# Channel sums and sums of squares of a layer norm, formed on GpSimd ahead of two matmuls

**Profiler page.** The page is one execution under the profiler, slowest core; times in us unless marked ns, Lnnn a source line. Parts: engine busy times, 40 slices in busy tenths (PEclk is TensorE's granted clock), DMA queues, the critical chain, the costliest instruction groups (busy, mean ns, idle before and its releaser), DMA issues.

```text
span 2048.5 us, 33431 instructions; the slowest of 8 cores (2041.0 to 2048.5 us)
## 1 busy us (share of the span) xinstructions
PE 1991.8 (97%) x10784; PEld 981.7 (48%) x10784; DVE 1296.9 (63%) x1871; ACT 985.2 (48%) x1856; POOL 146.8 (7%) x231
## 2 busy tenths in 40 slices
PE   4999999999999999999999999999899999999998
PEld 3554555455544555544445555554444444444443
DVE  3446656665545556668888878788565575566563
ACT  4342343134101111159988888888753344345331
POOL 1100000000231222000000000000000000000000
PEclk9999999999999999999999999999999999999999
DMA  9986775575396796561124121215744433443333
GB/s 217 201 224 198 199 214 161 168 202 178 96 227 163 205 228 200 184 151 62 37 86 116 52 73 52 88 47 123 169 183 166 183 147 142 185 163 147 147 127 139
DMA packets 81063, 309.68 MB, mean 151 GB/s; under 512 B 8192, under 2 KB 42112, under 8 KB 56960
## 3 DMA queue, kind: packets, MB, share of 16 engines
q1 hardware_dynamic: 75136, 269.79, 40.6%
q0 software_dynamic: 5760, 37.75, 11.2%
HBM read 242.63 MB, written 102.50 MB: 168 GB/s over the span
## 4 chain that ended last, share of the span: by engine, by line
PE 93%; DVE 2%; DMA 2%; issue 1%; ACT 1%; POOL 0%; DVEq 0%; SPq 0%; POOLq 0%; ACTq 0%
PE bank L916 55%; PE bank L1017 22%; PE bank L1004 5%; PE bank L925 3%; PE bank L963 2%; PE bank L971 2%; PE bank L953 2%; DMA ws<-wsl 1%; PE bank L944 1%; PE bank L943 1%; PE bank L991 1%; PE bank L992 1%; DMA hx_d<-S 1%; DVE mx L1411 1%; DMA xin<-xs 0%
## 5 line engine op out<-in xcount | busy, mean ns | idle before, releaser
L916 PE MATMUL bank<-hT,ws 128*128 128x512 bf16 x5376 | 1199.8, 381 | 15.0 <-DVE ag L1390 6.8
L916 PEld LDWEIGHTS bank<-hT,ws 128*128 128x128 bf16 x5376 | 523.6, 98 | 631.1 <-issue 26.8
L1122 ACT ACTIVATE th<-bank 128x512 f32<-128x512 f32 x200 | 116.0, 580 | 574.5 <-PE bank L916 547.0
L1017 PE MATMUL bank<-ws,mixC 128*128 128x512 bf16 x1024 | 241.9, 379 | 0.4 <-DVE mixC L1493 0.4
L1017 PE MATMUL bank<-ws,mixM 128*128 128x512 bf16 x1024 | 241.9, 379 | 0.0
L1191 ACT ACTIVATE junk<-r 128x512 bf16<-128x512 f32 x128 | 79.9, 624 | 284.6 <-DVE r L1504 257.3
L1504 DVE TENSOR_TENSOR r<-r,bank 128x512 f32<-128x512 f32 x128 | 86.9, 683 | 128.7 <-PE bank L1017 127.8
L1017 PEld LDWEIGHTS bank<-ws,mixC 128*128 128x128 bf16 x1024 | 100.1, 98 | 121.4 <-issue 0.9
L1017 PEld LDWEIGHTS bank<-ws,mixM 128*128 128x128 bf16 x1024 | 100.2, 98 | 120.8
L1133 ACT ACTIVATE P<-sc,nm 128x385 bf16<-128x385 f32 x256 | 154.8, 609 | 2.6 <-DVE nm L1413 1.1
L1346 DVE STREAM_TRANSPOSE S<-hst 128x512 bf16<-128x512 bf16 (+1 forms) x64 | 153.2, 2393 | 0.8
(11 more groups left out here) (109 smaller groups left out, 1855.9 us busy)
## 6 DMA issues: line engine op xcount, KB each, us to landing
xin<-xs SPq DMA_DIRECT2D x32, 1024.0 KB, 10.1
ws<-wsl POOLq DMA_DIRECT2D x32, 1024.0 KB, 15.6
hT<-ht_d SPq DMA_DIRECT2D x16, 2048.0 KB, 14.9
r<-xs SPq DMA_DIRECT2D x32, 1024.0 KB, 4.9
y<-r SPq DMA_DIRECT2D x31, 1024.0 KB, 3.8
ht_d<-hT SPq DMA_DIRECT2D x8, 2048.0 KB, 7.2
xn_d<-xn SPq DMA_DIRECT2D x24, 512.0 KB, 6.2
xt<-xn_d SPq DMA_DIRECT2D x96, 128.0 KB, 4.0
```

Source lines behind the costliest of these rows:

```text
L916: ins = e.matmul(pb[:, 0:n], lhsT=w3[:, k, col:col + 128], rhs=src[:, k, t0:t0 + n], start=(k == 0), stop=(k == 15))
L1017: ins = e.matmul(pb[:, :], lhsT=(mixC, mixM)[kh][j % 2][:, k, blk * 128:blk * 128 + 128], rhs=w8[:, k, :], start=(kh == 0 and k == 0), sto ...
L1122: e.activation(out=t[:, 0:n], in_=banks[bank_of[key]][:, c0:c0 + n], func=AF.Tanh, scale=0.5).then_inc(done, 1)
```

**Starting point.**

- time, median of 3 runs: 2050.74 us (2049.48 to 2052.69)
- span of the profiled execution, slowest core: 2048.5 us
- spans of the 8 cores: 2041.0 to 2048.5 us
- granted TensorE clock, mean of each core: 0.997 to 0.998
- TensorE (PE) busy: 1991.8 us (97%)
- VectorE (DVE) busy: 1296.9 us (63%)
- ScalarE (ACT) busy: 985.2 us (48%)
- GpSimd (POOL) busy: 146.8 us (7%)
- share of TensorE in the chain that ended last: 93%

**Computes.**

```python
def layer_norm(x, g, b):
    mu = jnp.mean(xf, axis=-1, keepdims=True)
    xc = xf - mu
    var = jnp.mean(xc * xc, axis=-1, keepdims=True)
    y = xc * lax.rsqrt(var + LN_EPS) * g + b

def conformer_conv(...):
    ...
    h = jax.nn.silu(layer_norm(h, ln_g, ln_b))
    return h @ w_pw

# conv_out = conformer_conv(...) * silu(c_gate)
# y = rms_norm(x + concat([conv_out, attn_out]) @ w_out, final_norm_g)
```

**Patch.** For tiles 2 to 7 the 16 statistics matmuls are replaced by two. ScalarE squares the 8 chunks into a tile of their own, two tiles ahead (at f = 6 and f = 7 of tile j - 2, four chunks each). GpSimd adds the 8 chunks and the 8 squares up in f32, 14 adds of 128 x 512 per tile, in three portions behind its powers of tile j - 2; the last add of each writes bf16. TensorE multiplies the two sums with the matrix of 1/1024 after f = 3 of tile j - 1. The load of a tile's chunks is issued one tile sooner. Tiles 0 and 1 keep the old form.

```diff
+SUMMED = 2
+SUM_FILL = 3
...
+        sqs = at("sqs", Z + 66560, [128, 8, 512], BF16)
+        acch = at("acch", Z + 57344, [128, 512], F32)
+        accq = at("accq", Z + 59392, [128, 512], F32)
+        sumh = at("sumh", Z + 61440, [128, 512], BF16)
+        sumq = at("sumq", Z + 62464, [128, 512], BF16)
...
+        def stats_before(j):
+            return 8 * min(j, SUMMED) + max(j - SUMMED, 0)
...
# SyncE
                     if j == 0 and f == 2:
+                        load_hc(2)
                         load_r(2)
...
                     if j > 0 and f == 0:
-                        load_hc(j + 1)
+                        load_hc(j + 2)
...
# GpSimd
+            def chunk_sums(j, cs):
+                h = hc[j % 2]
+                for c in cs:
+                    m = 7 * (j - SUMMED) + c - 1
+                    if c == 1:
+                        e.wait_ge(hc_in[j % 2], 16 * (j // 2 + 1))
+                        e.wait_ge(hc_sq_done, 8 * j + 8)
+                    if c == 7 and j > SUMMED:
+                        e.wait_ge(stat_done, stats_before(j))
+                    e.wait_ge(sumh_done, m)
+                    e.tensor_tensor(out=(acch if c < 7 else sumh)[:, :], in0=h[:, 0, :] if c == 1 else acch[:, :], in1=h[:, c, :], op=ALU.add).then_inc(sumh_done, 1)
+                    e.wait_ge(sumq_done, m)
+                    e.tensor_tensor(out=(accq if c < 7 else sumq)[:, :], in0=sqs[:, 0, :] if c == 1 else accq[:, :], in1=sqs[:, c, :], op=ALU.add).then_inc(sumq_done, 1)
             for n in range(32):
                 e.wait_ge(fin_ms, n + 1)
                 e.tensor_tensor(out=ssq2[:, n % 4:n % 4 + 1], in0=ssq2[:, n % 4:n % 4 + 1], in1=mhalf[:, 0:1], op=ALU.pow).then_inc(fin_pow, 1)
+                j, q = n // 4 + 2, n % 4
+                if n == 0:
...
+                if SUMMED <= j < NT and q < 3:
+                    chunk_sums(j, ((1, 2), (3, 4), (5, 6, 7))[q])
...
# TensorE
+            def summed_statistics(j):
+                claim(("s1", j))
+                claim(("s2", j))
+                e.wait_ge(sumh_done, 7 * (j - SUMMED + 1))
+                e.wait_ge(sumq_done, 7 * (j - SUMMED + 1))
+                e.matmul(banks[bank_of[("s1", j)]][:, :], lhsT=onesln[:, :], rhs=sumh[:, :], start=True, stop=True)
+                e.matmul(banks[bank_of[("s2", j)]][:, :], lhsT=onesln[:, :], rhs=sumq[:, :], start=True, stop=True).then_inc(stat_done, 1)
...
                     output(j, f)
-                    if f < 4 and j + 1 < NT:
+                    if f < 4 and j + 1 < SUMMED:
                         statistics(j + 1, (2 * f, 2 * f + 1))
+                    if f == SUM_FILL and SUMMED <= j + 1 < NT:
+                        summed_statistics(j + 1)
...
# ScalarE
+            def chunk_squares(j, chunks):
+                for c in chunks:
...
+                    e.activation(out=sqs[:, c, :], in_=hc[j % 2][:, c, :], func=AF.Square).then_inc(hc_sq_done, 1)
...
-                if j + 1 < NT:
+                if j + 1 < SUMMED:
                     squares(j + 1, (0, 1))
                 for f in range(16):
                     final_square(j, f)
+                    if f < 3 and j + 1 < SUMMED:
+                        squares(j + 1, (2 * f + 2, 2 * f + 3))
+                    if f in (6, 7) and SUMMED <= j + 2 < NT:
+                        chunk_squares(j + 2, range(4 * (f - 6), 4 * (f - 6) + 4))
                     if j + 1 < NT:
-                        if f < 3:
-                            squares(j + 1, (2 * f + 2, 2 * f + 3))
                         if f == 3:
                             inverse_deviation(j + 1)
                         if 4 <= f <= 11:
...
# VectorE
-                e.wait_ge(stat_done, 8 * j + 8)
+                e.wait_ge(stat_done, stats_before(j + 1))
```

More of the change, by code:

```diff
@@ L188, in tensor_order @@
             o.append(("out", j, f))
-            if f < 4 and j + 1 < NT:
+            if f < 4 and j + 1 < SUMMED:
                 stats(j + 1, (2 * f, 2 * f + 1))
+            if f == SUM_FILL and SUMMED <= j + 1 < NT:
+                stats(j + 1, (0,))
             if j == 0 and f in TAIL_OUT:
@@ L432, in build_nc @@
         pms_done = sem("pms_done")
+        sumh_done, sumq_done = sem("sumh_done"), sem("sumq_done")
         mhalf_set, pow_done, fin_pow, tail_done = sem("mhalf_set"), sem("pow_done"), sem("fin_pow"), sem("tail_done")
@@ L888, in _ @@
                 e.tensor_tensor(out=ssq2[:, n % 4:n % 4 + 1], in0=ssq2[:, n % 4:n % 4 + 1], in1=mhalf[:, 0:1], op=ALU.pow).then_inc(fin_pow, 1)
+                j, q = n // 4 + 2, n % 4
+                if n == 0:
+                    e.wait_ge(pe_unit, unit_value[("pv", 63)])
+                    e.wait_ge(mix_out[0], 128)
+                    e.wait_ge(mix_out[1], 128)
+                if SUMMED <= j < NT and q < 3:
+                    chunk_sums(j, ((1, 2), (3, 4), (5, 6, 7))[q])
         @block.tensor
@@ L1161, in squares @@
                     e.activation(out=sq[c % 2][:, :], in_=h[:, c, :], func=AF.Square).then_inc(hc_sq_done, 1)
+            def chunk_squares(j, chunks):
+                for c in chunks:
+                    if c == 0:
+                        e.wait_ge(hc_in[j % 2], 16 * (j // 2 + 1))
+                        if j == SUMMED:
+                            e.wait_ge(mix_out[0], 128)
+                            e.wait_ge(mix_out[1], 128)
+                        else:
+                            e.wait_ge(sumq_done, 7 * (j - SUMMED))
+                    e.activation(out=sqs[:, c, :], in_=hc[j % 2][:, c, :], func=AF.Square).then_inc(hc_sq_done, 1)
             def inverse_deviation(j):
```

**Estimate beforehand.** The prediction took TensorE to bound the output stage, with the layer norm's chain almost as long: 2050.7 - 18.0 (matmuls removed) + 17.6 (squares) + 7 (GpSimd's adds) = 2057 us, range 2042 to 2071.

**Effect.** Slower: a run takes 1.7% more time than it did.

With the change the kernel took 2084.65 us (2084.02 to 2085.6), against 2050.93 us before: a ratio of 1.0168 with a 95% interval of 1.0156 to 1.0181. It is slower by 33.7 us; the profiled spans of the slowest core differ by 2082.5 - 2048.5 = 34.0 us.

A forecast was written before the change was run, and what follows sets the result against it.

The forecast's parts named there:

- The bound: Output stage: TensorE limits the time, busy 70.00 us in the 70 us of one tile, 327 matmuls of 0.214 us.
- the gain: TensorE in the output stage: fourteen matmuls less in each of six tiles remove 18.0 us, 3.0 us a tile.
- The second path: Next tile's layer norm, from the mean's copy to its last product: ends 0.84 us before the pointwise matmuls that wait for it.
- The squares: Eight on ScalarE inside the layer norm's chain: chain grows 3.8 us, TensorE waits 2.9 us a tile, 17.6 us in all.
- the price of GpSimd beside VectorE: GpSimd's adds lengthening the layer norm's chain: an estimated 1.2 us a tile, 7 us in six tiles.
- GpSimd's own deadline: Between last square and next power VectorE waits for: about 5.5 us, 1.4 us for each of the first four adds.

**Why the prediction missed.**

The main cause of the slowdown is that GpSimd's adds run beside VectorE's layer norm and lengthen the VectorE instructions that read two operands from SBUF at that time. With all 14 adds of a tile moved behind that chain, and nothing else altered, the kernel took 2041.47 us instead of 2084.65: 27.8 us of TensorE's waits went, and with them the fall of its clock that the longer waits had brought, 14.7 us.

- The bound and the gain were right. TensorE bounds this stage, and 84 matmuls of 0.214 us are worth 18 us: with adds and squares both taken out of the layer norm's chain the kernel took 2031.35 us, 19.0 us less than the 2050.34 us that the kernel before took beside it. (The stretch of 70 us that the prediction calls one tile is a little short of a tile, 72.5 us; the price of a matmul does not depend on it.)
- The second path was right. The layer norm of the next tile ended 0.84 us before the pointwise matmuls in the tile that was read, and all of the loss came through that point: TensorE waits there 37.5 us in six tiles, where it waited for nothing. In the other five tiles that gap was 0.90 to 1.19 us, and the matmuls start 0.25 to 0.35 us after the product that releases them, so 0.84 us happens to be about the average slack.
- The squares were over-priced. The prediction said that eight squares inside the chain lengthen it by 3.8 us a tile. They cost 2.4 us: with the adds out of the way VectorE waited (31.9 - 17.6) / 6 us longer for ScalarE, and TensorE waited 1.6 us a tile instead of the forecast 2.9. The eight took 4.3 us in two runs of four. Only one spare interval, the 0.7 us between an affine and its use, had been counted as slack; ScalarE's short idle times before its tanh, which fell from 15.2 to 7.8 us over the stage, took up 1.2 us a tile more.
- The step that failed is the price of GpSimd beside VectorE, "I put 1.2 us a tile on this". It was 4.6 us a tile: 22.8 us on the three lines of the layer norm over six tiles, which is 3.8 us in each, and 0.8 us on the final norm. The reason was named (an add that slows VectorE's reads of SBUF), but the size was taken from the time that GpSimd had before its next power (the power -0.5 of one column that the final norm waits for), and the powers were never late: GpSimd sat idle for 1.62 us ahead of the one that fell between the adds. The price should have been worked out per VectorE instruction: eight of the 14 adds fall into the chain, and in one tile seven instructions with two operands in SBUF that ran beside them lost 0.36 to 0.95 us each, 4.6 us together.
- A term was missing, the clock. The prediction let TensorE wait and then go on at full speed. After waits of 6.1 to 6.5 us the granted clock had fallen from its level of 2.4 GHz to 1.2 GHz (0.50 from 1772.3 to 1776.0 us in one tile, 1.00 from 1778.0 on), and the 64 pointwise matmuls of a tile took 16.2 to 16.6 us instead of 13.98: 14.7 us in all. Filling the wait with matmuls that do no useful work took the time from 2084.65 to 2070.25 us.

The errors add up. The squares' waits were 9.7 us and not 17.6, the adds' 37.5 - 9.7 = 27.8 us and not 7, the clock cost 14.7 us and not nothing: -7.9 + 20.8 + 14.7 = 27.6 us, which is 2084.65 - 2057. The over-priced squares hid part of the under-priced adds.

An estimate from the Trainium skill, 1.1 us for the f32 add of 512 columns ("GPSIMD Engine Reference", section "Elementwise — side-by-side cycle accounting"), agrees with the trace: 1.15 us undisturbed. The duration of the add was not the trouble, and meeting GpSimd's own deadline was the wrong test. The Trainium skill also says ("GPSIMD Engine Reference", section "Key points") that GpSimd shares its SBUF interfaces with VectorE, in contention with VectorE instructions that have two SBUF inputs; the trace agrees, with 1.05 to 1.64 us for such instructions beside an add against 0.69, and 0.67 us for one with an input in PSUM.

**What to carry to other kernels.**

Before work is moved to an idle GpSimd, look at what VectorE does in the same microseconds: if its instructions there read two operands from SBUF and stand in a chain with little slack, price the loss on each of them, not on GpSimd's own time. The place of the work can matter more than its amount; the same adds cost 43 us inside the chain and nothing behind it. A wait of TensorE costs more than its length once the granted clock falls behind it; here 14.7 us came on top of 37.5 us of waits.

**What the runs showed of the hardware.**

- Two-operand instructions of GpSimd and VectorE looked in the trace of the changed kernel as if they took turns. The product at 1755.22 began inside an add that ended at 1755.72, and ended 0.55 us after that add; the next add, begun at 1755.68, ended 1.01 us after that product. A final norm (2.35 us undisturbed, 3.16 us here) stretched an add that began inside it to 3.21 us, against 1.15 us undisturbed. That they take strict turns is read from such rows only and was not tested by itself.
- VectorE's residual, with one operand in PSUM, was not touched: its mean over 128 instructions is 0.68 us in the kernel without the adds and in the one with them, and one that ran wholly inside an add took 0.67 us.
- TensorE's granted clock did not fall after waits of 1.5 to 1.9 us (64 pointwise matmuls in 13.97 us), and fell after waits of 4.3 to 6.5 us (15.5 to 16.8 us). The Trainium skill ("TensorE: Matmul & The Clock Gate", Part 1) says that a gate sets TensorE's clock by how busy TensorE has recently been; the kernel whose wait was filled with extra matmuls agrees, as its clock stayed at 0.996 to 0.998.
